# Mixer arithmetic of VectorE through PSUM, and the conformer half of the output projection first

## The edit

The lower parts of VectorE's half of the tokens are now formed bank by bank, with the turned tokens kept in PSUM instead of `region`. The softplus series and the partial sums of the four-tap convolution lie in PSUM instead of SBUF. The turn of the parameters moves from before the first chunk on TensorE to behind it, and ScalarE casts weight half 2 ahead of the parameters. In the output projection the conformer rows (the second half of the contraction) come first: ScalarE's SiLU goes ahead of the last root and GELU, VectorE splits the conformer rows before the last step of the recurrence, and both operands are taken in that order.

```diff
@@ -110,6 +110,7 @@
 
 IN_ORDER = [("value", 0), ("gate", 0), ("value", 1), ("gate", 1), ("x", 0), ("g", 0), ("value", 2), ("gate", 2),
             ("value", 3), ("gate", 3), ("x", 1), ("g", 1), ("x", 2), ("x", 3), ("g", 2), ("g", 3)]
+LRU_BANK = (6, 6, 7, 6)
 QUARTER_OF = {"x": 0, "g": 1, "value": 2, "gate": 3}
 
 
@@ -371,7 +372,7 @@
         def raw_part(j):
 
             slot, b = raw_slot[j // 2 % RAW], j % 2
-            return slot[:, :, b * P:(b + 1) * P] if j < 2 * len(IN_ORDER) else slot[:, b * CT:(b + 1) * CT, :]
+            return slot[:, :, b * P:(b + 1) * P] if j < 2 * len(IN_ORDER) else slot[:, (1 - b) * CT:(2 - b) * CT, :]
 
         def split_part(w, j):
 
@@ -618,6 +619,10 @@
                     act.wait_ge(w_used, j - 1)
                 nc.scalar.copy(split_part(w_hi, j), raw_part(j)).then_inc(w_hi_ready, 1)
 
+            def upper_halves(first, last):
+                for j in range(first, last + 1):
+                    upper_w(j)
+
             act.wait_ge(norm_turned, 1)
             nc.scalar.copy(norm_p[:, :], psum[:, 3, 0:ROWS_N]).then_inc(norm_p_ready, 1)
             act.wait_ge(norm_p_ready, 1)
@@ -639,8 +644,7 @@
                         nc.scalar.copy(part_hi[part], dst[part]).then_inc(hi_act, 1)
 
             even_banks(h_in_t, h_turned, ht_act, N_G0, N_B0, split=True)
-            upper_w(0)
-            upper_w(1)
+            upper_halves(0, 2)
             act.wait_ge(params_turned, 1)
             nc.scalar.copy(chan, psum[:, 7, 0:ROWS_A + TAP_ROWS]).then_inc(chan_ready, 1)
             act.wait_ge(chan_ready, 1)
@@ -705,13 +709,9 @@
                 act.wait_ge(cvar_ready, 1)
                 nc.scalar.activation(conf_rstd, psum[:, 7, 0:SEQ], ACT.Sqrt, bias=eps[:, 0:1]).then_inc(conf_root, 1)
 
-            def upper_halves(first, last):
-                for j in range(first, last + 1):
-                    upper_w(j)
-
-
-
-            upper_halves(2, 5)
+
+
+            upper_halves(3, 5)
             conf_gate(0)
             upper_halves(6, 9)
             conf_gate(1)
@@ -746,13 +746,13 @@
             lru_decays(3)
             first_out = 2 * len(IN_ORDER)
             upper_w(first_out)
-            lru_root(3)
-            lru_gelu(3)
             act.wait_ge(conf_normed, 1)
             for c in range(CT):
                 ins = nc.scalar.activation(mix_t[:, CT + c, :], conv[:, c], ACT.Silu, bias=chan[:, R_CLB + c:R_CLB + c + 1],
                                            scale=chan[:, R_CLG + c:R_CLG + c + 1])
             ins.then_inc(conf_done, 1)
+            lru_root(3)
+            lru_gelu(3)
             for j in range(first_out + 1, first_out + 2 * OUT_CHUNKS):
                 upper_w(j)
 
@@ -886,23 +886,22 @@
                     dve.wait_ge(turned_sem, f + 1)
                     for k in range(4):
                         kk = 4 * (f % 4) + k
-                        ins = V.tensor_scalar(out=dst[:, kk, (f // 4) * P:(f // 4 + 1) * P], in0=psum[:, 4 + f % 4, k * P:(k + 1) * P],
+                        bank = psum[:, 4 + f % 4, k * P:(k + 1) * P]
+                        ins = V.tensor_scalar(out=bank if split else dst[:, kk, (f // 4) * P:(f // 4 + 1) * P], in0=bank,
                                               scalar1=norm_p[:, g + kk:g + kk + 1], scalar2=norm_p[:, b + kk:b + kk + 1],
                                               op0=ALU.mult, op1=ALU.add)
+                    if split:
+
+                        link(ins)
+                        part = bank_part(f)
+                        bank = psum[:, 4 + f % 4, :].rearrange("p (k t) -> p k t", k=4)
+                        V.tensor_copy(part_hi[part], bank).then_inc(hi_vec, 1)
+                        dve.wait_ge(hi_vec, f // 2 + 1)
+                        ins = V.tensor_tensor(part_lo[part], bank, part_hi[part], ALU.subtract)
                     ins.then_inc(done, 1)
-                    if split:
-
-                        dve.wait_ge(done, f // 2 + 1)
-                        part = bank_part(f)
-                        V.tensor_copy(part_hi[part], dst[part]).then_inc(hi_vec, 1)
 
             dve.wait_ge(norm_p_ready, 1)
-            odd_banks(h_in_t, h_turned, ht_vec, N_G0, N_B0, split=True)
-            dve.wait_ge(hi_vec, 4)
-            for f in range(1, 4 * TT, 2):
-                part = bank_part(f)
-                ins = V.tensor_tensor(part_lo[part], h_in_t[part], part_hi[part], ALU.subtract)
-            ins.then_inc(h_lo_ready, 1)
+            odd_banks(None, h_turned, ht_vec, N_G0, N_B0, split=True)
 
 
             dve.wait_ge(gain_here[0], 32)
@@ -917,6 +916,7 @@
 
 
             lam = chan[:, R_LAM:R_LAM + CT]
+            series = psum[:, 7, 400:400 + CT]
             dve.wait_ge(chan_ready, 1)
             V.scalar_tensor_tensor(out=decay[:, 0, :], in0=lam, scalar=-1.0, in1=lam, op0=ALU.mult, op1=ALU.min).then_inc(rates_in, 1)
             dve.wait_ge(rates_exp, 1)
@@ -924,14 +924,14 @@
             link(V.reciprocal(decay[:, 2, :], decay[:, 2, :]))
             link(V.tensor_tensor(decay[:, 2, :], decay[:, 2, :], decay[:, 1, :], ALU.mult))
             link(V.tensor_tensor(decay[:, 3, :], decay[:, 2, :], decay[:, 2, :], ALU.mult))
-            link(V.tensor_scalar(out=decay[:, 4, :], in0=decay[:, 3, :], scalar1=1.0 / 17, scalar2=None, op0=ALU.mult))
+            link(V.tensor_scalar(out=series, in0=decay[:, 3, :], scalar1=1.0 / 17, scalar2=None, op0=ALU.mult))
             for n in range(15, 1, -2):
-                link(V.scalar_tensor_tensor(out=decay[:, 4, :], in0=decay[:, 4, :], scalar=1.0 / n, in1=decay[:, 3, :],
+                link(V.scalar_tensor_tensor(out=series, in0=series, scalar=1.0 / n, in1=decay[:, 3, :],
                                             op0=ALU.add, op1=ALU.mult))
-            link(V.scalar_tensor_tensor(out=decay[:, 4, :], in0=decay[:, 4, :], scalar=1.0, in1=decay[:, 2, :],
+            link(V.scalar_tensor_tensor(out=series, in0=series, scalar=1.0, in1=decay[:, 2, :],
                                         op0=ALU.add, op1=ALU.mult))
             link(V.tensor_scalar(out=decay[:, 5, :], in0=lam, scalar1=-1.0, scalar2=0.0, op0=ALU.mult, op1=ALU.max))
-            link(V.scalar_tensor_tensor(out=decay[:, 5, :], in0=decay[:, 4, :], scalar=2.0, in1=decay[:, 5, :],
+            link(V.scalar_tensor_tensor(out=decay[:, 5, :], in0=series, scalar=2.0, in1=decay[:, 5, :],
                                         op0=ALU.mult, op1=ALU.add))
             V.tensor_scalar(out=decay[:, 6, :], in0=decay[:, 5, :], scalar1=LRU_C, scalar2=None, op0=ALU.mult)
             V.tensor_scalar(out=decay[:, 7, :], in0=decay[:, 5, :], scalar1=-LRU_C, scalar2=None, op0=ALU.mult).then_inc(rates_ready, 1)
@@ -967,14 +967,15 @@
             def lru_conv(i):
                 dve.wait_ge(lru_in_ready, i + 1)
                 b = i % 2
-                m = taps([a_in[:, b, c] for c in range(2)], lru_in[:, b], R_LCW, R_LCB, LRU_TAPS - 1, i)
+                partial = [psum[:, LRU_BANK[i], c * SEQ:(c + 1) * SEQ] for c in range(2)]
+                m = taps(partial, lru_in[:, b], R_LCW, R_LCB, LRU_TAPS - 1, i)
                 for c in range(2):
                     cc = 2 * i + c
                     k = LRU_TAPS - 1
                     dve.wait_ge(vec, m - 1 + c)
                     ins = V.scalar_tensor_tensor(out=a_in[:, b, c], in0=lru_in[:, b, c, k:k + SEQ],
                                                  scalar=chan[:, R_LCW + k * CT + cc:R_LCW + k * CT + cc + 1],
-                                                 in1=a_in[:, b, c], op0=ALU.mult, op1=ALU.add)
+                                                 in1=partial[c], op0=ALU.mult, op1=ALU.add)
                 ins.then_inc(a_in_ready, 1)
 
             def lru_drive(i):
@@ -1036,13 +1037,12 @@
                 ins = V.tensor_tensor(conv[:, c], conv[:, c], conf_rstd, ALU.mult)
             ins.then_inc(conf_normed, 1)
             lru_drive(3)
+            dve.wait_ge(w_used, 2 * len(IN_ORDER))
+            dve.wait_ge(conf_done, 1)
+            split_mix(CT, CT)
             lru_back(3)
-
-            dve.wait_ge(w_used, 2 * len(IN_ORDER))
             dve.wait_ge(lru_done, PAIRS)
             split_mix(0, CT)
-            dve.wait_ge(conf_done, 1)
-            split_mix(CT, CT)
 
 
             for n in range(OUT_CHUNKS - 1):
@@ -1350,12 +1350,6 @@
 
             turn_rows(norm_ready, 0, h_turned)
 
-            pe.wait_ge(params_here, 16 * 10)
-            pe.wait_ge(ht_vec, 4)
-            nc.tensor.transpose(psum[:, 7, 0:ROWS_A], raw_a[0:ROWS_A, :], ident[0:ROWS_A, 0:ROWS_A])
-            nc.tensor.transpose(psum[:, 7, ROWS_A:ROWS_A + P], raw_t[:, 0, :], ident[:, :])
-            n = TAP_ROWS - P
-            nc.tensor.transpose(psum[:, 7, ROWS_A + P:ROWS_A + TAP_ROWS], raw_t[0:n, 1, :], ident[0:n, 0:n]).then_inc(params_turned, 1)
             pe.wait_ge(hi_act, 4)
             pe.wait_ge(hi_vec, 4)
 
@@ -1372,7 +1366,8 @@
 
```

(16 more changed lines are left out.)

## The program it belongs to

```python
h = layer_norm(x, ln_in_g, ln_in_b)
z = einsum("btd,dc->btc", h, w_in)                 # 2048 -> 4 x 1024: lru_x, lru_g, conf_v, conf_g
a_in  = causal_depthwise_conv(lru_x, lru_conv_w, lru_conv_b)            # 4 taps
a_out = gelu(lru_g) * rg_lru(a_in, w_a, b_a, w_x, b_x, lam)             # softplus(-lam) sets the decay
b_c   = causal_depthwise_conv(conf_v * sigmoid(conf_g), conf_conv_w, conf_conv_b)   # 31 taps
b_out = silu(layer_norm(b_c, conf_ln_g, conf_ln_b))
mix = einsum("btc,cd->btd", concatenate([a_out, b_out], -1), w_out)     # 2048 -> 2048
h = layer_norm(ALPHA * h + mix, ln1_g, ln1_b)
ffn = hier_moe(h, ...)       # top-1 group of 4, top-2 of 8 experts; all 32 experts' weights are read
h = layer_norm(ALPHA * h + ffn, ln2_g, ln2_b)
```

## Baseline

| | |
|---|---|
| timed, median of 3 | 1386.62 us |
| profiled execution, its own time | 1389.36 us |
| its span in the trace | 1387.6 us |
| TensorE (PE) busy | 1076.0 us, 78% |
| VectorE (DVE) busy | 521.3 us, 38% |
| ScalarE (ACT) busy | 255.2 us, 18% |
| GpSimd (POOL) busy | 273.5 us, 20% |
| read from HBM | 462.42 MB, 335 GB/s over the span |

### Its profile

One profiled execution on the slowest core, in us unless ns is written; L12 is line 12 of the kernel. 1 busy time (PEld: TensorE's weight loads), 2 busy tenths in 40 slices (PEclk: granted clock), 3 DMA queues, 4 the chain that ended last, 5 costly groups with the idle time before them and its releaser, 6 DMA issues.

```text
span 1387.6 us, 19750 instructions
## 1 busy us (share of the span) xinstructions
PE 1076.0 (78%) x8444; PEld 645.1 (46%) x8444; DVE 521.3 (38%) x940; ACT 255.2 (18%) x370; POOL 273.5 (20%) x91
## 2 busy tenths in 40 slices
PE   3899987899759857899678966676689967896661
PEld 2899976899733422454242422232245424242220
DVE  7897898711562352112211221211211321122116
ACT  4334545723300100101010100000010101010001
POOL 6588744578730000000000000000000000000002
PEclk8899988999969969999999998888799999999886
DMA  9355533298719969999999999999999999999992
GB/s 272 122 183 183 182 122 122 64 327 280 300 57 375 407 254 421 421 421 421 421 419 422 422 420 420 421 421 420 421 421 420 414 422 421 420 421 421 421 413 95
DMA packets 107459, 465.86 MB, mean 336 GB/s; under 512 B 7015, under 2 KB 56615, under 8 KB 57063
## 3 DMA queue, kind: packets, MB, share of 16 engines
q1 hardware_dynamic: 105840, 459.30, 82.7%
q0 software_dynamic: 960, 5.03, 1.0%
q10 hardware_dynamic: 567, 0.21, 0.1%
HBM read 462.42 MB, written 2.10 MB: 335 GB/s over the span
## 4 chain that ended last, share of the span: by engine, by line
PE 35%; SPq 33%; DVE 13%; DMA 12%; issue 3%; ACT 2%; POOL 1%; DVEq 0%; ACTq 0%
PE psum L1324 34%; SPq L416 22%; SPq L421 11%; DMA ring<-in_exp_w_down 6%; DMA ring<-in_exp_w_up 4%; DVE psum L953 2%; DVE act_lo L904 1%; DMA w_raw<-in_w_out 1%; POOL w_lo L545 1%; DVE region L1195 1%; DVE scratch L948 1%; DVE act_lo L1008 1%; ACT w_hi L619 1%; DVE scratch L953 1%; DVE scratch L993 1%
## 5 line engine op out<-in xcount | busy, mean ns | idle before, releaser
L1324 PE MATMUL psum<-ring,turned 128*32 128x256 f32 (+2 forms) x3584 | 366.9, 460 | 112.2 <-DMA ring<-in_exp_w_up 104.3
L1195 DVE TENSOR_TENSOR region<-region,psum 128x512 f32<-128x512 f32 x256 | 160.3, 682 | 550.0 <-PE psum L1324 550.0
L1324 PEld LDWEIGHTS psum<-ring,turned 128*32 128x32 f32 (+2 forms) x3584 | 150.7, 126 | 327.3 <-DMA ring<-in_exp_w_up 155.0
L545 POOL TENSOR_TENSOR w_lo<-w_raw,w_hi 128x2048 fp32r<-128x2048 f32 x48 | 222.7, 4647 | 107.7 <-ACT w_hi L619 107.5
L1324 PE MATMUL psum<-ring,rows 128*32 128x512 f32 (+2 forms) x1024 | 185.4, 692 | 51.8 <-DMA ring<-in_exp_w_down 47.9
L580 POOL TENSOR_TENSOR region<-region,ring 128x1152 f32<-128x1152 f32 x1 | 3.2, 3200 | 981.0 <-ACT region L843 981.0
L1324 PEld LDWEIGHTS psum<-ring,rows 128*32 128x32 f32 (+2 forms) x1024 | 49.0, 129 | 154.9 <-issue 99.3
L619 ACT CAST w_hi<-w_raw 128x2048 fp32r<-128x2048 f32 x48 | 91.1, 1903 | 152.4 <-PE psum L1324 144.1
L1324 PE MATMUL psum<-rows,turned 32*128 32x512 f32 (+2 forms) x512 | 101.2, 651 | 0.8 <-ACT rows L806 0.8
L1324 PEld LDWEIGHTS psum<-turned,scaling 128*128 128x128 f32 x704 | 83.9, 195 | 31.3 <-issue 22.8
L1324 PE MATMUL psum<-turned,scaling 128*128 128x128 f32 x704 | 91.1, 284 | 5.9 <-ACT turned L780 4.7
(11 more groups left out here) (206 smaller groups left out, 754.2 us busy)
## 6 DMA issues: line engine op xcount, KB each, us to landing
ring<-in_exp_w_gate SPq DMA_DIRECT2D x128, 1024.0 KB, 24.7
ring<-in_exp_w_up SPq DMA_DIRECT2D x128, 1024.0 KB, 27.0
ring<-in_exp_w_down SPq DMA_DIRECT2D x128, 1024.0 KB, 25.8
w_raw<-in_w_in SPq DMA_DIRECT2D x16, 2048.0 KB, 8.8
w_raw<-in_w_out SPq DMA_DIRECT2D x8, 2048.0 KB, 8.9
rows<-in_x SPq DMA_DIRECT2D x2, 1024.0 KB, 6.3
scratch<-in_ln_in_g POOLq DMA_DIRECT2D x1, 1024.0 KB, 9.7
scratch<-in_ln_in_b POOLq DMA_DIRECT2D x1, 1024.0 KB, 12.6
```

The costliest lines, as they stand in the source:

```text
L545: nc.gpsimd.tensor_tensor(split_part(w_lo, j), raw_part(j), split_part(w_hi, j), ALU.subtract).then_inc(w_lo_ready, 1)
L1195: V.tensor_tensor(dst, dst, psum[:, bank, :], ALU.add).then_inc(added, 1)
L1324: return nc.tensor.matmul(dst, lhs, rhs, start=first, stop=last)
```

## Measured

Change in run time: -0.69%.

The changed kernel takes 1378.05 us (median of 10 runs, 1373.22 to 1381.78), the kernel before, timed again beside it, 1387.63 us (10 runs, 1382.96 to 1390.03). The ratio is 0.9931, 95% interval 0.9915 to 0.9947: 9.6 us faster, where 23 had been forecast, and 4 us above the forecast's range of 1354 to 1374. The profiled execution's span is 1376.3 us, 11.3 less than before.

A forecast was written before the change was run, and what follows sets the result against it. From 56 us TensorE was taken as almost always busy in the mixers, waiting mostly for VectorE. Start 6, middle 15 and end of the mixers 2 sum to 23 us: 1386.6 - 23 = 1363 us, between 1354 and 1374.

The forecast's parts named there:

- The middle: 172 to 226 us, VectorE on the path: convolutions of pairs 1 and 2 cost about 3.4 us each, counted as 15 us won.
- The end of the mixers: TensorE's 5.9 us wait for the mix: conformer rows start the projection some 4 us earlier, recurrent rows later; 2 us won.
- the risk named for them: Slower side: upper half 3 and recurrent rows each hold TensorE over 10 us more, the middle is bound by matmuls; 1394 us.
- The start: 28.8 to 39.1 us: TensorE's 10.3 us wait for the tokens' low parts goes, of which 6 us are kept.
- The doubt named: At the start, ScalarE's upper half 3 waits for the decay rates, behind VectorE's gain and shift (four operations, 9 us).
- What is won in the mixers passes one for one to the end: Behind the mixers the weight stream runs flat at about 421 GB/s, so time won earlier should come through one for one.
- The decay series adds nothing of its own: The decay series' 14 us are spent mostly beside a busy TensorE, so shortening them adds no gain of its own.

## Review

### Why the prediction was right on the side and wrong on the size

The forecast was 1363 us, 23 us faster, between 1354 and 1374 (1386.6 - 23 is 1363.6). The change took 1378.05 us, 9.6 us faster. The main cause of the gain is the four-tap convolution: with its partial sums alone moved to PSUM the kernel took 1372.68 us, 15.2 under the kernel before. The main cause of the miss is the output projection: with the order of its two halves alone put back, the changed kernel took 1369.22 us, inside the range. The rest of the miss lies at the start.

- **The middle, forecast at 15 us from the four-tap convolutions, whose taps in SBUF stretched beside GpSimd: right.** Between the start of VectorE's convolution of channel pair 1 and TensorE's third gate product, which waits for the convolution of pair 2, 14.5 us were won. Each of the two convolutions on the chain cost about 3.3 us, where about 3.4 had been summed. The convolution's part of the change alone won 14.4 us there. One stretch of VectorE did not vanish but moved: in the kernel before the product of the drive took 4.93 us and the one behind the scan 0.69, in the changed kernel 1.35 and 4.90.
- **The end of the mixers, forecast at plus 2 us (the projection some 4 us earlier with the conformer rows first, less what the later recurrent rows cost): the step that failed most.** It took for granted that one more split on VectorE costs what a free one costs. The first cast for the output projection began at 249.38 us instead of 266.74, but 16.1 of these 17.4 us had been won earlier, so the order brought 1.3 us and not 4. And then VectorE's split of the recurrent rows (a cast and a subtraction) met two subtractions of GpSimd and took 5.48 + 6.52 us instead of 1.23 + 2.29, with nothing left on TensorE to cover it. The first output chunk ended only 9.1 us earlier, so 7.0 us were given back. TensorE's two waits for the recurrent rows came to 5.9 us, where the risk named for them was over 10. With GpSimd held until that split was done, and nothing else changed, the two operations took 1.23 and 2.29 us, the chunk ended at 265.36 instead of 273.17 us, and the kernel took 1371.48 us. With GpSimd held the order as such was about even (0.4 us won from the third gate product to the end of that chunk), less than the 2 us forecast; the loss is the meeting, which was left out of the sum.
- **The start, forecast at 6 of the 10.3 us for which TensorE had waited for the lower parts of the tokens: mis-sized, 1.6 came through.** The lower parts were there in time: TensorE began with them at 29.61 us instead of 39.11. The doubt named was the right one, that ScalarE's cast of weight half 3 waits for the decay rates, which stand behind VectorE's gain and shift of the rows, but these four operations were priced at 9 us. They could not start before 33.47 us, as gain and shift had not landed and VectorE stood idle for 6.8 us, and they took 17.5 us: the first multiplication met two subtractions of GpSimd in a row and took 10.82 us instead of 2.28. TensorE waited 7.6 us. It began with half 3 still 3.7 us earlier than before (54.63 against 58.32 us), and 2.1 of these went in its first two groups of 16 matmuls, 3.78 and 2.50 us instead of 2.08 each, with a granted clock of 0.50 over 54.6 to 58.2 us (1.2 of 2.4 GHz). With the rates put ahead of gain and shift the kernel took 1378.91 us: the four operations held the first convolution instead. With them left out altogether it took 1365.7 us.
- **What is won in the mixers passes one for one to the end: right within a few us.** Behind the projection the lead over the kernel before was 9.3 us, at the end of the span 11.3. Of the difference 2.1 us lie in one group: 80 matmuls of the first expert took 12.99 instead of 15.07 us (granted clock 0.91 over 390 to 410 us, against 0.78 over 399.5 to 420 us in the kernel before). The stretch from the first gate weights behind the projection to the first weights after the ordering of the experts took between 138.6 and 143.1 us in the one profiled execution of each of the seven kernels. Over this stretch the lead of the changed kernel with the old order of the projection grew from 15.7 to 20.2 us, so differences of this size at the end are not the mixers' alone.
- **The decay series adds nothing of its own: not contradicted.** Its seven middle steps fell from 14.4 to 1.2 us, and the path shows no gain from it; no run changed it alone.

The Trainium skill, page "SBUF — State Buffer", section "SBUF: two separate sides", says that VectorE and GpSimd share one pair of ports under an exclusive lock held for the whole instruction, and that two-port modes and two SBUF inputs of VectorE need it. The trace agrees: the cast of the recurrent rows took 5.48 us beside GpSimd's subtraction and 1.23 us with GpSimd held, and taps with one operand in PSUM kept about 0.39 us each beside GpSimd's subtractions.

### What to carry to other kernels

Where VectorE worked beside a GpSimd that subtracts, an operation with one operand in PSUM kept its own time, and one with all of them in SBUF took its own time and up to about one GpSimd instruction more (4.6 us here). With two of them back to back it was once 8.5 us more. So the operations on the path are the ones to move. When the order of such operations changes, look up which of them then meets GpSimd and whether another engine still has work to cover it; here one added wait on GpSimd was worth 6.6 us. Freeing one wait at the start only hands the path to what stands behind it in the same queue, so read that queue to its end, with the transfers that it waits for, before counting the wait as won.

### What the runs showed that was not expected

- Size does not protect an operation: two steps of 8 columns from SBUF to SBUF took 3.73 and 4.35 us in the changed kernel, between neighbours in PSUM of 0.17 us, while one of the same form took 0.17 us at 52.83 us, when GpSimd stood idle (VectorE's timeline, 55 to 64 us):

```profile
55.33 0.17 DVE L931 SCALAR_TENSOR_TENSOR psum<-psum,scratch 128x8 f32<-128x8 f32 x1
55.54 3.73 DVE L933 TENSOR_SCALAR scratch<-scratch 128x8 f32<-128x8 f32 x1
59.31 0.17 DVE L934 SCALAR_TENSOR_TENSOR scratch<-psum,scratch 128x8 f32<-128x8 f32 x1
59.51 4.35 DVE L936 TENSOR_SCALAR scratch<-scratch 128x8 f32<-128x8 f32 x1
```

- PSUM is not free: VectorE's cast of 512 columns took 0.69 us from PSUM in the changed kernel and 0.43 us from SBUF in the kernel before, four times each. The Trainium skill, page "VectorE: DVE Perf Modes", section "Why PSUM operands drop a tier", puts a float32 operation with a PSUM operand at the plain rate; the trace agrees.
- A short idle of TensorE cost twice: after its waits of 3.18 and 2.71 us in the first output chunk, 16 matmuls took 3.75 and 3.54 us, against 2.08 us in the next chunk. The granted clock was 0.50 over 261.2 to 265 us (1.2 of 2.4 GHz), 0.56 over 267.7 to 271.2 us, and 1.00 over the two microseconds behind.
